# Opening three weight units by token halves at five norm borders of a two-layer encoder step

## The chip, the cores and the metric

The kernel runs on one core of one Trainium2 chip. The metric is the device time of one execution in microseconds (us), the lower the better; the median over three executions is compared.

## The reference, cut to what matters

Two request groups (512 prompt tokens and 64 sample tokens, 576 together) pass through two layers with the same weights. Every sub-layer is wrapped in two norms:

```python
def rmsnorm(x, g):
    y = xf * lax.rsqrt(jnp.mean(xf * xf, axis=-1, keepdims=True) + EPS)
    return y * g

for l in range(DEPTH):
    h = rmsnorm(x, norm_pre[l, 0])
    x = x + 0.5 * rmsnorm(swiglu(h, ffn1_gu[l], ffn1_down[l]), norm_post[l, 0])
    h = rmsnorm(x, norm_pre[l, 1])
    # three token mixers from one input projection h @ w_in[l], then one output projection
    x = x + rmsnorm(mix, norm_post[l, 1])
    h = rmsnorm(x, norm_pre[l, 2])
    x = x + rmsnorm(memory_attention(h, ...), norm_post[l, 2])
    h = rmsnorm(x, norm_pre[l, 3])
    x = x + 0.5 * rmsnorm(swiglu(h, ffn2_gu[l], ffn2_down[l]), norm_post[l, 3])
```

A border here is the place where one sub-layer ends and the next begins: the output's post-norm, the addition to x, and the pre-norm of what follows. There are eight pre-norms, numbered pn 0 to 7 (4 for each layer).

## The kernel before, in words

Activations lie feature-major: 128 features on the partitions, 8 feature tiles (KD), 576 tokens along the free axis, in two halves of 288 (HT). The weights come as units, one per 128 output features: 8 (or 11 in the down projection) weight blocks of 128x128, which SyncE loads (`load`, L329) into one of three slots (NW = 3, unit u in slot u % 3). The load of unit u waits for the products of unit u - 3. ScalarE then rounds a unit to its high part (`split`, L969), VectorE subtracts to get the low part (`split`, L1399), and TensorE forms three products for each block (high by high, low by high, high by low) in a reduced float32 format; it waits for the low part with `wlo_r`. The activations h have a high part (ScalarE, L982) and a low part (VectorE, L1407) as well.

The pre-norm is not applied to h before the products. The gain is folded into h, and the factor 1/rms of each token (`rinv`) is multiplied into a unit's result when it leaves PSUM. The sum of squares over the features comes from TensorE: a product of a matrix of ones with the squares, in full float32 (`pre_sum`, L424), 8 products for one half of the tokens, one after each feature tile.

At a border VectorE works through the update of x by token halves (`update`, L1461, L1470, L1407: scale y, add to x, low part of h; per feature tile and half), and ScalarE follows with the high part and the square (`pre_piece`, L982, L984, L988). Between the tiles both have other jobs, given as a table `beside` of index (half times 8 plus tile) and job: the split of the next unit, a root, and so on. `upcoming(u)` is the split of unit u. TensorE's side is `opening` (L378 products): in an opening after the first, unit a (the first of the new phase) takes the first half tile by tile as h arrives, with a sum product behind each tile; then unit a+1 takes the first half; then unit a the second half, gated tile by tile; then unit a+1 the second half. For the second half the squares are stored (`second_home`), VectorE adds the eight to one (`add_second`, L1427 and L1428), and TensorE sums that one with a single product (`pre_sum_second`, L429) in unit a+2, which runs over all tokens. The split of unit a+2 stands at index 15 of ScalarE's table (L1090, L1372) and behind the update on VectorE.

Five borders use this opening: pn 1 and 5 into the input projection (IN), pn 3 and 7 into the second feed-forward (F2), pn 4 into the first feed-forward of layer 1 (F1). The opening of pn 0 (F1 of layer 0) is of another form, and the border before memory attention (pn 2 and 6) has its own code.

In a feed-forward, gate and up units alternate. `wide_unit` (L405, L407) computes them over 1,152 columns (high and low part of h side by side) into three PSUM banks of two sets, PW. Units a and a+1 of an opening lie in the PSUM pair PL instead. The results are taken in `pair(n)`: gate by rinv (L1492 for n = 0), SiLU on ScalarE (L1057), up by rinv (L1502), their product (L1505), its high part (ScalarE, L1064) and low part (L1508), with the splits of units a+2n+2 and a+2n+3 between. In the input projection the result tiles leave with L1724 and L1727.

Each engine runs its instructions in the order written; there is no other scheduling.

Of the kernel before, what the change touches and what calls it, by code (L numbers as in the profile page):

```python
# [104 lines left out]

NW = 3
HALF = [slice(0, HT), slice(HT, T)]
# [8 lines left out]
def hybrid_trunk(nc, i, o):  # L116
    ctx = ExitStack()
    with ctx:
# [55 lines left out]
        sqh = [place(f"sqh{n}", [P, KD, HT], F32, G + w_) for n, w_ in enumerate((19456, 4608))]  # L174
        xtok = place("xtok", [P, NCH + 1, D], F32, G)
# [52 lines left out]
        PW = [PS[:, 2 + 3 * n:5 + 3 * n, :] for n in range(2)]  # L228
# [7 lines left out]
        w_l = [sem(f"w_loaded{s}") for s in range(NW)]  # L236
# [45 lines left out]
        rawu = lambda s, c: raw[:, s, c]  # L282
        whi = lambda s, c: w_hi[:, s, c]
        wlo = lambda s, c: w_lo[:, s, c]
# [30 lines left out]
        def _(sp):  # L315
# [9 lines left out]
            def load(u, kt, src):  # L325

                if u >= NW:
                    sp.wait_ge(unit_d, u - NW + 1)
                sp.dma_start(raw[:, u % NW, 0:kt * P].rearrange("p (k m) -> p k m", k=kt), src).then_inc(w_l[u % NW], 16)  # L329
# [27 lines left out]
        def _(pe):  # L357
# [13 lines left out]
            def pieces(ws, slot, h, k, hi, lo, k0, first, last, gate=None):  # L371

                for n, (a, b) in enumerate(((0, 0), (1, 0), (0, 1))):
# [4 lines left out]
                    m = mm(PL[slot][:, h, 0:HT], wt(ws)(a, k), (hi, lo)[b][:, k0 + k, HALF[h]],  # L378
# [3 lines left out]
            def unit(u, slot, ws, hi, lo, kt=KD, k0=0, first=True, last=True, middle=None, order=None):  # L382
# [3 lines left out]
                for k in order or range(kt):  # L386
                    if middle and k in middle:
                        middle[k]()
                    for a, b in ((0, 0), (1, 0), (0, 1)):
                        for h in range(2):  # L390
                            m = mm(PL[slot][:, h, 0:HT], wt(ws)(a, k), (hi, lo)[b][:, k0 + k, HALF[h]],  # L391
                                   start=(first and n == 0), stop=(last and n == 3 * kt - 1))
                        n += 1
# [26 lines left out]
            def pre_sum(pn, h, k):  # L420
# [3 lines left out]
                mm(PX[0][:, h, 0:HT], ones, sqp[:, piece(pn, h, k) % 4, :], start=(k == 0), stop=(k == KD - 1)).then_inc(qsq_d, 1)  # L424

            def pre_sum_second(pn):

                pe.wait_ge(qadd_r, pn)
                mm(PX[0][:, 1, 0:HT], ones, second_home(pn)[:, 0, :], start=True, stop=True).then_inc(qsq_d, 1)  # L429

            def close(pn, units, hi, lo, kt):

                for h in range(2):
                    for s, (u, k0) in enumerate(units):
                        if h == 0:
                            pe.wait_ge(wlo_r, u + 1)
                        for k in range(kt):
                            m = pieces(u % NW, 1, h, k, hi, lo, k0, s == 0 and k == 0, s == len(units) - 1 and k == kt - 1)
# [9 lines left out]
            def close_two(pn, a, t, hi, lo):  # L448

                for h in range(2):  # L450
                    for s in range(2):
# [4 lines left out]
                        for k in range(KD):  # L456
                            m = pieces(u % NW, s, h, k, hi, lo, 0, k == 0, k == KD - 1)
# [5 lines left out]
            def opening(pn, a, t):  # L463

                pe.wait_ge(wlo_r, a + 1)
                if pn == 0:
# [8 lines left out]
                    pe.wait_ge(wlo_r, a + 2)  # L475
# [3 lines left out]
                    m.then_inc(unit_d, 1)  # L479
                    return  # L480
                pe.wait_ge(tile_e, t - 1)
                for h in range(2):
                    for k in range(KD):
                        m = pieces(a % NW, 0, h, k, h_hi, h_lo, 0, k == 0, k == KD - 1, gate=upto(pn, h, k))
                        if h == 1 and k == KD - 1:
                            m.then_inc(unit_d, 1)
                        if h == 0 and k == 1:
                            if (pn - 1) % 4 == 2:
                                post_begin(pn - 1, 1)
                            post_sum(pn - 1, 1)  # L490
                        if h == 0:
                            pre_sum(pn, h, k)
                    if h == 0:
                        pe.wait_ge(half_e, pn)
                        pe.wait_ge(wlo_r, a + 2)
                    else:
                        pe.wait_ge(tile_e, t)
                    for k in range(KD):
                        m = pieces((a + 1) % NW, 1, h, k, h_hi, h_lo, 0, k == 0, k == KD - 1)
# [1546 lines left out]
```

## Time and profile before

| what | value |
|---|---|
| median of 3 executions | 2857.54 us (2855.26 to 2858.48) |
| profiled execution's own time | 2854.48 us |
| its span, first to last instruction | 2852.7 us |
| granted TensorE clock, mean | 0.990 of full |
| TensorE matmul busy | 2767.0 us (97%) |
| TensorE weight load busy | 2578.0 us (90%) |
| VectorE busy | 1502.9 us (53%) |
| ScalarE busy | 1065.7 us (37%) |
| GpSimd busy | 107.1 us (4%) |
| chain that ended last | TensorE 89%, VectorE 7%, ScalarE 2%, DMA 1%, issue 1% |

The busy share says how long an engine had something in work; a matmul that is pipelined behind another counts as busy. The chain is followed back from the last instruction, at each step to what released it. In the names below, PE is TensorE, DVE VectorE, ACT ScalarE.

### The profile page before, as it was taken

The numbers are of one execution on the slowest core, as the hardware profiler recorded it, in microseconds if no ns is written. First come the engines' busy times: TensorE is split into PE (matmuls) and PEld (weight loads), VectorE is DVE, ScalarE is ACT, GpSimd is POOL, SyncE is SP. The second block draws the span as 40 slices with busy tenths as digits, with TensorE's granted clock in tenths as the row PEclk, the third lists the DMA queues.
The fourth block names the chain that finished last, engine by engine and source line by source line (L and its number), as shares of the span: only waits on it lengthen the run. The fifth ranks groups of instructions, "written<-read, shape, count | busy, mean of one in ns | idle before, by whom it ended". The sixth has DMA issues, their size and how long they took to land.

```text
span 2852.7 us, 44015 instructions
## 1 busy us (share of the span) xinstructions
PE 2767.0 (97%) x18888; PEld 2578.0 (90%) x18888; DVE 1502.9 (53%) x2058; ACT 1065.7 (37%) x1567; POOL 107.1 (4%) x126
## 2 busy tenths in 40 slices
PE   8999999998999999999999999999989999999997
PEld 7999999997988889999989999999869888999996
DVE  5555326757563465552365552366576546555423
ACT  4333324325453343332243332242264434333322
POOL 0000000001100100000000000000001001000000
PEclk9999999999999999999999999999999999999998
DMA  3222332222233222322222322222223232222321
GB/s 109 85 81 81 91 87 61 68 73 81 89 98 101 70 67 81 87 87 82 77 74 81 88 86 82 77 75 60 76 78 104 89 89 67 82 85 84 88 82 63
DMA packets 420901, 233.07 MB, mean 82 GB/s; under 512 B 7124, under 2 KB 415736, under 8 KB 420760
## 3 DMA queue, kind: packets, MB, share of 16 engines
q1 hardware_dynamic: 414544, 210.33, 25.3%
q0 software_dynamic: 5984, 20.59, 2.2%
q8 instruction: 111, 1.82, 0.3%
q14 instruction: 30, 0.25, 0.0%
q10 hardware_dynamic: 232, 0.08, 0.0%
HBM read 219.44 MB, written 11.54 MB: 81 GB/s over the span
## 4 chain that ended last, share of the span: by engine, by line
PE 89%; DVE 7%; ACT 2%; DMA 1%; issue 1%; ACTq 0%; POOL 0%; DVEq 0%; POOLq 0%
PE PS L405 36%; PE PS L391 20%; PE PS L407 18%; PE PS L378 4%; PE PS L365 3%; PE PS L869 1%; DVE y_two L1461 1%; PE PS L587 1%; DVE x L1470 1%; PE PS L896 1%; DVE at_w L1774 1%; DVE h_two L1407 1%; DVE w_lo L1399 1%; DMA raw<-in_w_out_dram 1%; ACT w_hi L969 1%
## 5 line engine op out<-in xcount | busy, mean ns | idle before, releaser
L405 PE MATMUL PS<-h_two,w_hi 128*128 128x288 f32 (+2 forms) x4032 | 923.6, 337 | 4.4 <-DVE ut L1502 4.4
L1399 DVE TENSOR_TENSOR w_lo<-raw,w_hi 128x1024 fp32r<-128x1024 f32 (+1 forms) x372 | 489.2, 1315 | 648.1 <-ACT w_hi L969 645.6
L969 ACT ACTIVATE w_hi<-raw 128x1024 fp32r<-128x1024 f32 (+1 forms) x372 | 413.0, 1110 | 564.8 <-DMA raw<-in_ffn_down_dram 264.1
L405 PEld LDWEIGHTS PS<-h_two,w_hi 128*128 128x128 f32 x4032 | 605.7, 188 | 5.4 <-DVE ut L1502 5.1
L407 PE MATMUL PS<-h_two,w_lo 128*128 128x288 f32 x2688 | 571.4, 294 | 0.0
L407 PEld LDWEIGHTS PS<-h_two,w_lo 128*128 128x128 f32 x2688 | 471.5, 188 | 58.4
L405 PE MATMUL PS<-a_two,w_hi 128*128 128x288 f32 (+2 forms) x1848 | 422.8, 337 | 0.0
L391 PE MATMUL PS<-h_two,w_hi 128*128 128x288 f32 x2048 | 382.3, 300 | 0.0
L391 PEld LDWEIGHTS PS<-h_two,w_hi 128*128 128x128 f32 x2048 | 305.3, 189 | 4.9 <-issue 2.3
L405 PEld LDWEIGHTS PS<-a_two,w_hi 128*128 128x128 f32 x1848 | 277.5, 188 | 0.0
L407 PE MATMUL PS<-a_two,w_lo 128*128 128x288 f32 x1232 | 261.9, 294 | 0.0
L407 PEld LDWEIGHTS PS<-a_two,w_lo 128*128 128x128 f32 x1232 | 216.2, 188 | 26.7
L391 PE MATMUL PS<-h_two,w_lo 128*128 128x288 f32 x1024 | 218.6, 295 | 0.0
L977 ACT ACTIVATE sq<-PS 128x576 f32<-128x576 f32 x168 | 109.4, 651 | 216.9 <-PE PS L407 216.9
L391 PEld LDWEIGHTS PS<-h_two,w_lo 128*128 128x128 f32 x1024 | 164.5, 188 | 0.0
L1064 ACT ACTIVATE a_two<-ut 128x576 f32 (+1 forms) x88 | 60.4, 686 | 230.8 <-DVE ut L1505 230.8
L1927 POOL TENSOR_TENSOR acc<-acc,sq 128x576 f32<-128x576 f32 x46 | 65.7, 1429 | 1839.4 <-ACT sq L1004 1662.8
L1057 ACT ACTIVATE sg<-gt 128x576 f32<-128x576 f32 x88 | 60.4, 686 | 145.2 <-DVE gt L1489 140.5
L378 PE MATMUL PS<-h_two,w_hi 128*128 128x288 f32 x384 | 101.5, 337 | 12.8 <-DVE h_two L1407 12.0
L1508 DVE TENSOR_TENSOR a_two<-ut,a_two 128x576 f32 (+1 forms) x88 | 66.7, 758 | 87.9 <-ACT a_two L1064 87.9
L1436 DVE TENSOR_TENSOR ut<-PS,sq 128x576 f32<-128x576 f32 x84 | 63.6, 757 | 65.4 <-ACT sq L977 65.4
L1436 DVE TENSOR_TENSOR gt<-PS,sq 128x576 f32<-128x576 f32 x84 | 63.5, 756 | 60.4 <-ACT sq L977 60.3
(330 smaller groups left out, 3415.0 us busy)
## 6 DMA issues: line engine op xcount, KB each, us to landing
raw<-in_ffn_gu_dram SPq DMA_DIRECT2D x176, 512.0 KB, 3.8
raw<-in_ffn_down_dram SPq DMA_DIRECT2D x64, 704.0 KB, 4.5
raw<-in_w_in_dram SPq DMA_DIRECT2D x52, 512.0 KB, 3.9
raw<-in_w_out_dram SPq DMA_DIRECT2D x16, 512.0 KB, 3.7
raw<-in_w_mk_dram SPq DMA_DIRECT2D x16, 512.0 KB, 3.5
raw<-in_w_mv_dram SPq DMA_DIRECT2D x16, 512.0 KB, 3.6
raw<-in_w_mq_dram SPq DMA_DIRECT2D x16, 512.0 KB, 3.6
raw<-in_w_mo_dram SPq DMA_DIRECT2D x16, 512.0 KB, 3.6
```

What stands on the lines that cost most here:

```text
L365: m = mm(out, lhs(a, k), rhs(b, k), start=(first and n == 0), stop=(last and n == 3 * kt - 1))
L378: m = mm(PL[slot][:, h, 0:HT], wt(ws)(a, k), (hi, lo)[b][:, k0 + k, HALF[h]], start=(first and n == 0), stop=(last and n == 2))
L391: m = mm(PL[slot][:, h, 0:HT], wt(ws)(a, k), (hi, lo)[b][:, k0 + k, HALF[h]], start=(first and n == 0), stop=(last and n == 3 * kt - 1))
L405: mm(PW[slot][:, j, 0:c1 - c0], wt(ws)(0, k), row[:, c0:c1], start=begin, stop=end and j == 2, skip_group_check=True)
L407: m = mm(PW[slot][:, j, 0:HT], wt(ws)(1, k), row[:, HALF[j]], start=False, stop=end, skip_group_check=True)
L969: A(whi(c % NW, slice(0, words)), rawu(c % NW, slice(0, words)), ACT.Copy).then_inc(whi_r, 1)
L977: A(to, flat(PS[:, 3 + 3 * slot:5 + 3 * slot, :])[:, HT:HT + T], ACT.Copy).then_inc(part_r, 1)
L1057: A(sg[:, :], gt[:, :], ACT.Silu).then_inc(sg_r, 1)
L1399: TT(wlo(c % NW, w_), rawu(c % NW, w_), f32(whi(c % NW, w_)), ALU.subtract).then_inc(wlo_r, 1)
L1436: return TT(halves(out), PW[slot][:, 0:2, 0:HT], halves(part), ALU.add)
L1508: TT(a_lo[:, at, :], ut[:, :].rearrange(o1, o=1), f32(a_hi[:, at, :]), ALU.subtract).then_inc(alo_r, 1)
L1927: nc.gpsimd.tensor_tensor(acc[:, :], acc[:, :], sq[:, m % 2, :], ALU.add).then_inc(acc_r, 1)
```

## The change

- **Opening.** Unit a+2 joins the opening by halves. Order on TensorE: unit a first half with the 8 sums; units a+1 and a+2 first half; then the second half in steps with a lag of 3: step k does tile k of unit a, and from k = 3 on tile k-3 of units a+1 and a+2 and a float32 sum product of tile k-3's squares. `add_second` and the single product go at these borders; they stay at pn 2 and 6.
- **PSUM.** Unit a lies in PX[0] (banks 0 and 1), a+1 in PL[0], a+2 in PL[1]; the sums move to PX[1]; the two wide sets PW become banks 0 to 2 and 3 to 5.
- **Splits.** The split of unit a+2 moves from index 15 to index 10 of ScalarE's table, and on VectorE from behind the update to index 11. Behind the update stands the split of unit a+3.
- **A fourth weight slot** for unit a+3 of F1, IN and F2 alone: its load waits for the products of unit a-1 and not of unit a.
- **Feed-forward.** TensorE's loop starts at unit a+3, after the first half's root. In `pair(0)` both splits go; `pair(1)` takes the gate of unit a+2 from PL[1] without a partial sum; pairs 1 to 3 are unrolled, the loop has 5 turns for 6. At pn 0 units a+1 and a+2 run by halves, ungated.

```diff
+FOURTH = [unit_base(0, phase) + 3 for phase in ("F1", "IN", "F2")]
+slot_of = lambda u: NW if u % UNITS in FOURTH else u % NW
+        S3 = [PX[0], PL[0], PL[1]]
-        PW = [PS[:, 2 + 3 * n:5 + 3 * n, :] for n in range(2)]
+        PW = [PS[:, 3 * n:3 * n + 3, :] for n in range(2)]
+        sums_of = lambda pn: PX[0] if pn % 4 == 2 else PX[1]
             def load(u, kt, src):
-                if u >= NW:
+                if slot_of(u) == NW:
+                    if u > NW:
+                        sp.wait_ge(unit_d, u - NW)
+                elif u >= NW:
                     sp.wait_ge(unit_d, u - NW + 1)
             def opening(pn, a, t):
...
                 pe.wait_ge(tile_e, t - 1)
-                for h in range(2):
-                    for k in range(KD):
-                        m = pieces(a % NW, 0, h, k, h_hi, h_lo, 0, k == 0, k == KD - 1, gate=upto(pn, h, k))
...
-                    for k in range(KD):
-                        m = pieces((a + 1) % NW, 1, h, k, h_hi, h_lo, 0, k == 0, k == KD - 1)
+                for k in range(KD):
+                    pieces(a % NW, 0, 0, k, h_hi, h_lo, 0, k == 0, k == KD - 1, gate=upto(pn, 0, k))
...
+                    pre_sum(pn, 0, k)
+                for n in (1, 2):
+                    pe.wait_ge(wlo_r, a + n + 1)
+                    if n == 2:
+                        pe.wait_ge(half_e, pn)
+                    for k in range(KD):
+                        other(n, 0, k)
+                lag = 3
+                for k in range(KD + lag):
+                    if k < KD:
+                        m = pieces(a % NW, 0, 1, k, h_hi, h_lo, 0, k == 0, k == KD - 1, gate=upto(pn, 1, k))
+                        if k == KD - 1:
+                            m.then_inc(unit_d, 1)
+                    if k == lag:
+                        pe.wait_ge(tile_e, t)
+                    if k >= lag:
+                        for n in (1, 2):
+                            m = other(n, 1, k - lag)
+                            if k == KD + lag - 1:
+                                m.then_inc(unit_d, 1)
+                        pe.wait_ge(qsq_r, upto(pn, 1, k - lag))
+                        q = mm(sums_of(pn)[:, 1, 0:HT], ones, second_home(pn)[:, k - lag, :], start=(k == lag), stop=(k == KD + lag - 1))
+                        if k == KD + lag - 1:
+                            q.then_inc(qsq_d, 1)
             def ffn(l, pu, pd, pn, f):
                 opening(pn, a, t)
-                for n in range(6):
-                    pe.wait_ge(tile_e, t + 1 + n)
-                    wide_unit(a + 2 + n, n % 2, (a + 2 + n) % NW, h_two, middle={1: lambda: pre_sum_second(pn)} if pn and n == 0 else None)
+                pe.wait_ge(rs_r, 2 * pn + 1)
+                for n in range(3, 8):
+                    pe.wait_ge(tile_e, t + (n - 2 if n < 5 else n - 1))
+                    wide_unit(a + n, (n - 3) % 2, slot_of(a + n), h_two)
 # ScalarE, at the five borders (indices 3 to 5 and 9 as before):
-                    9: lambda: pre_root(pn + 1, 0), 15: lambda: upcoming(e + 2),
-                    16: lambda: (raw_tile(..., e, 0), pre_root(pn + 1, 1))})
+                    9: lambda: pre_root(pn + 1, 0), 10: lambda: upcoming(e + 2),
+                    16: lambda: (upcoming(e + 3), raw_tile(..., e), pre_root(pn + 1, 1))})
 # ScalarE, pair(n) of the feed-forward:
-                    act.wait_ge(gt_r, turn * 3 + (KF * f + n + 1))
+                    if n == 1:
+                        act.wait_ge(tile_e, t + 3)
+                    else:
+                        act.wait_ge(gt_r, turn * 3 + ((KF - 1) * f + max(n, 1)))
                     A(sg[:, :], gt[:, :], ACT.Silu).then_inc(sg_r, 1)
-                    split(a + 2 * n + 3, words, turn)
                     if n:
+                        split(a + 2 * n + 3, words, turn)
 # VectorE:
-                update(pn, 0.5, {4: lambda: last_y(pn, 1), 6: lambda: upcoming(e + 1), 7: lambda: post_root(pn, 1)})
-                upcoming(e + 2)
-                add_second(pn + 1)
+                update(pn, 0.5, {4: lambda: last_y(pn, 1), 6: lambda: upcoming(e + 1), 7: lambda: post_root(pn, 1), 11: lambda: upcoming(e + 2)})
+                upcoming(e + 3)
                 pre_root(pn + 1, 0)
                 pre_root(pn + 1, 1)
 # VectorE, pair(0): gate from sg, up from PL[0], no split; pair(1): split(a+4), gate from PL[1], split(a+5), ...
```

## Rows read from the trace of the kernel before

**Rows 1.** Waits of TensorE over the whole run: engine, waiting line, releaser: us, times, longest.

```profile
PE PS L378 <- DVE h_two L1407: 12.0, 23, 1.1
PE PS L405 <- DVE ut L1502: 4.4, 3, 1.5
```

**Rows 2.** Chain that ended last, in order of time: start us, us, what.

```profile
442.55 0.48 PE PS L418 x2
...
740.56 6.38 PE PS L391 x48
...
1869.48 5.12 PE PS L378 x25
```

**Rows 3.** Timeline of TensorE, border into IN, layer 0: start us, us, what, idle before.

```profile
451.27 0.29 PE L378 MATMUL PS<-h_two,w_hi 128*128 128x288 f32 x1
...
459.64 0.43 PE L378 MATMUL PS<-h_two,w_hi 128*128 128x288 f32 x2
...
466.76 0.54 PE L378 MATMUL PS<-h_two,w_hi 128*128 128x288 f32 x2 [0.49 <-DVE h_two L1407]
...
471.69 0.42 PE L391 MATMUL PS<-h_two,w_hi 128*128 128x288 f32 x2
```

**Rows 4.** Timeline of ScalarE, the same border.

```profile
462.56 0.43 ACT L984 ACTIVATE sqh<-x 128x288 f32<-128x288 f32 x1
462.89 0.52 ACT L982 ACTIVATE h_two<-x,par 128x288 fp32r<-128x288 f32 x1
...
467.88 1.04 ACT L969 ACTIVATE w_hi<-raw 128x1024 fp32r<-128x1024 f32 x1
```

**Rows 5.** Timeline of VectorE, the same border.

```profile
462.69 0.52 DVE L1407 SCALAR_TENSOR_TENSOR h_two<-x,par,h_two 128x288 fp32r<-128x288 f32 x1
...
468.96 1.23 DVE L1399 TENSOR_TENSOR w_lo<-raw,w_hi 128x1024 fp32r<-128x1024 f32 x1 [0.77 <-ACT w_hi L969]
470.10 2.14 DVE L1427 TENSOR_TENSOR sqh<-sqh 128x1152 f32<-128x1152 f32 x2
...
479.16 0.76 DVE L1727 SCALAR_TENSOR_TENSOR proj<-PS,rinv 128x576 f32<-128x576 f32 x1 [0.46 <-PE PS L391]
```

**Rows 6.** Timeline of TensorE at the three borders into a feed-forward (pn 3, 4, 7).

```profile
993.51 0.37 PE L378 MATMUL PS<-h_two,w_hi 128*128 128x288 f32 x1
...
1005.16 0.42 PE L378 MATMUL PS<-h_two,w_hi 128*128 128x288 f32 x2
...
1026.78 0.79 PE L405 MATMUL PS<-h_two,w_hi 128*128 128x288 f32 x3 [1.46 <-DVE ut L1502]
...
1425.01 0.29 PE L378 MATMUL PS<-h_two,w_hi 128*128 128x288 f32 x1
...
1454.28 0.79 PE L405 MATMUL PS<-h_two,w_hi 128*128 128x288 f32 x3 [1.47 <-DVE ut L1502]
...
2393.75 0.37 PE L378 MATMUL PS<-h_two,w_hi 128*128 128x288 f32 x1
...
2426.32 0.80 PE L405 MATMUL PS<-h_two,w_hi 128*128 128x288 f32 x3 [1.50 <-DVE ut L1502]
```

**Rows 7.** Timeline of ScalarE and VectorE behind the second root at pn 4.

```profile
1448.31 1.28 ACT L1047 ACT_TABLE_LOAD   x1
...
1449.87 0.76 DVE L1492 TENSOR_TENSOR gt<-sg,rinv 128x576 f32<-128x576 f32 x1
...
1455.05 0.69 ACT L1064 ACTIVATE a_two<-ut 128x576 fp32r<-128x576 f32 x1 [2.75 <-DVE ut L1505]
```

**Rows 8.** Timeline of TensorE and VectorE, border into IN, layer 1.

```profile
1852.50 0.29 PE L378 MATMUL PS<-h_two,w_hi 128*128 128x288 f32 x1
...
1881.50 0.76 DVE L1727 SCALAR_TENSOR_TENSOR proj<-PS,rinv 128x576 f32<-128x576 f32 x1 [0.47 <-PE PS L391]
```

**Rows 9.** Windows there: from:to, length, busy of PE, PEld, DVE, ACT, POOL, then granted clock, DMA share, GB/s.

```profile
1870.00:1872.00 2.00, 2.00 (x10) 2.00 (x10) 1.81 (x2) 0.69 (x2) 0.00 (x0) 0.50 0.28 76
1872.00:1874.00 2.00, 2.00 (x13) 2.00 (x13) 1.93 (x4) 0.00 (x0) 0.00 (x0) 0.74 0.65 195
```

**Rows 10.** All weight loads: time from issue to landing.

```profile
DMA to landing us min/median/max: 3.3/3.8/10.8
```

More of the change, by code:

```diff
@@ L106 @@
 NW = 3
+FOURTH = [unit_base(0, phase) + 3 for phase in ("F1", "IN", "F2")]
+slot_of = lambda u: NW if u % UNITS in FOURTH else u % NW
+loads_of = lambda u: sum(slot_of(v) == slot_of(u) for v in range(u + 1))
 HALF = [slice(0, HT), slice(HT, T)]
@@ L377, in pieces, with unit @@
                         pe.wait_ge(lo_r, gate)
-                    m = mm(PL[slot][:, h, 0:HT], wt(ws)(a, k), (hi, lo)[b][:, k0 + k, HALF[h]],
+                    m = mm(S3[slot][:, h, 0:HT], wt(ws)(a, k), (hi, lo)[b][:, k0 + k, HALF[h]],
                            start=(first and n == 0), stop=(last and n == 2))
                 return m
-            def unit(u, slot, ws, hi, lo, kt=KD, k0=0, first=True, last=True, middle=None, order=None):
+            def unit(u, out, ws, hi, lo, kt=KD, k0=0, first=True, last=True, middle=None, order=None):
                 pe.wait_ge(wlo_r, u + 1)
@@ L549, in _ @@
                 opening(pn, a, t)
-                for m in range(2, NHG):
-                    pe.wait_ge(tile_e, t + m - 1)
-                    unit(a + m, m % 2, (a + m) % NW, h_hi, h_lo, middle={1: lambda: pre_sum_second(pn)} if m == 2 else None)
+                for m in range(3, NHG):
+                    pe.wait_ge(tile_e, t + m - 2)
+                    unit(a + m, in_slot(m), slot_of(a + m), h_hi, h_lo)
                 def i_rows():
@@ L714, in _ @@
                     pe.wait_ge(tile_e, t + m - 1)
[L715 removed]
+                    unit(a + m, in_slot(m), (a + m) % NW, h_hi, h_lo, middle=beside)
                 def turn(n):
@@ L927, in _ @@
                     u = a + 2 * m + 1
-                    unit(u, X_SLOT["Q", m], u % NW, h_hi, h_lo, middle=beside)
+                    unit(u, PL[X_SLOT["Q", m]], u % NW, h_hi, h_lo, middle=beside)
                 def last_attended():
@@ L1064, in pair @@
                     A(a_hi[:, at, :], ut[:, :].rearrange("p (o t) -> p o t", o=1), ACT.Copy).then_inc(ahi_r, 1)
-                pair(0)
-                with act.Fori(0, 6) as r:
-                    for n in range(1, 4):
+                for n in range(4):
+                    pair(n)
+                with act.Fori(0, 5) as r:
+                    for n in range(4, 7):
                         pair(n, turn=r)
@@ L1512, in ffn @@
                     setup()
-                with v.Fori(0, 6) as r:
-                    for n in range(1, 4):
+                for n in range(1, 4):
+                    pair(n)
+                with v.Fori(0, 5) as r:
+                    for n in range(4, 7):
                         pair(n, turn=r)
```

155 lines of the change are left out of this document (77 added, 78 removed).

## The prediction

> **What bounds the kernel now.** I read the busy table first: TensorE is at work for 97% of the span and the chain of waits runs through it for 89%, so time is lost or won only as work of TensorE or as its idle time. The waits of TensorE say where it idles because of the borders: 12.0 us in 23 waits for the low part of h, and 4.4 us in 3 waits for the up tile of a feed-forward's first pair [rows 1]. There are five borders that the change touches in earnest, so what it can win there is small: about 3 us a border at most, if nothing comes in its place.
>
> Two prices of TensorE are needed. A unit of 48 products of 288 columns takes 6.38 us, 0.133 us a product, and one float32 sum product of 288 columns, which the trace shows as two instructions, takes 0.48 us [rows 2]. A feed-forward's wide unit has the same number of columns and I take 6.3 us for it: below 6.38 by a rounding that does not matter here.
>
> The timeline of TensorE at the border into IN (layer 0) gives the shape of a border. The first product of unit a is at 451.27, unit a+1 starts its first half at 459.64, the second half of unit a waits tile by tile (466.76 is one of these waits), and unit a+2 starts at 471.69 [rows 3]. VectorE takes the tile of unit a+2 at 479.16, directly behind TensorE [rows 5], so unit a+3 starts at 479.1: 27.85 us after the start of the border. Of these, 144 products are 19.1 us and ten sums 4.8 us, so idle time is about 3.9 us. I measure each border by the start of a later unit from now on.
>
> **What the change adds: seven sum products a border.** The second half had one sum, and now has eight: 7 by 0.48 = 3.4 us of TensorE for each border, 17 us for five. The three adds that go from VectorE took 2.14 us for two and about half a us for the third [rows 5]. TensorE hardly waited for them: unit a+2 ran on its first tile while they ran. They therefore buy almost nothing by themselves. The added sums cost nothing only if they fall into waits. I check that by the pace. In the second half VectorE delivers a tile of h in 1.17 us (the wait at 466.76 is one of a series at this distance). A step of TensorE with units a, a+1, a+2 and a sum is 9 by 0.133 + 0.48 = 1.68 us, slower than VectorE. So the waits of the second half go, and the sums lie on TensorE's own path. Bounds: all eight sums in waits would make the term 0, none 3.4 us a border; the pace rows are near to none, and I take 3.4.
>
> **What it moves: the split of unit a+2.** TensorE now needs the low part of unit a+2's weights when unit a+1 has done its first half. At IN this is 459.64 + 24 by 0.133 = 462.8. When is it ready? ScalarE's job at index 10 comes behind the piece of index 10, whose square starts at 462.56, and in place of the next piece at 462.89 [rows 4]. The split takes 1.04 us there [rows 4]: 463.93. VectorE reaches its index 11 behind the low part that starts at 462.69, at 463.1, waits for ScalarE, and takes 1.23 us [rows 5]: 465.2. TensorE stands for 465.2 - 462.8 = 2.4 us. Queued behind that wait on TensorE is everything, the second half too; on VectorE the wait of 0.8 us and the 1.2 us of work put off the rest of the second half, which TensorE no longer needs so early. The weights themselves are not late: the load was issued when the last unit of the old phase ended and 3.8 us is the median to landing [rows 10].
>
> From 465.2 on: first half of a+2, 24 by 0.133 = 3.2; three steps of unit a alone, 1.2; five full steps of 1.68, 8.4; three steps without unit a, 6 by 0.133 + 0.48 = 1.28 each, 3.8. By then h is always ahead (VectorE's last low part would be at about 470). Unit a+3 starts at 465.2 + 16.6 = 481.8, 30.55 us after the start of the border, against 27.85 before: **+2.7 us**. The same sum from the other side: 3.4 us of sums, and idle time from 3.9 to 3.2. In these steps the waits for squares and for PSUM cost nothing; the squares are a lag of three tiles old, and bank pair PX[0] is free since the old phase.
>
> IN of layer 1 has the same stretch (start at 1852.50) but unit a+2 is done at 1881.46 [rows 8], 28.96 us, because the clock was at the lower level there, below. Against 30.55 this is **+1.6 us** if the clock stays up.
>
> **The three borders into a feed-forward.** Here I compare the start of unit a+4. Before, unit a+3 started at 1026.78, 1454.28 and 2426.32, with borders that began at 993.51, 1425.01 and 2393.75 [rows 6]; add 6.3 us for unit a+3: 39.6, 35.6 and 38.9 us. After, pn 4 runs as IN does, so its last sum ends 30.55 us after the start. At pn 3 unit a ends its first half at 1005.16 [rows 6], 11.65 us after the start. The split of a+2 comes 5.6 us behind that point as at IN (465.2 - 459.6), then again 16.6 us: 33.85 us. The same for pn 7.
>
> The wait for the up tile (1.5 us) goes, because unit a+3 has a PSUM set of its own and its weights are split. What is late next is the split of unit a+4. It stands behind the whole of the first pair on ScalarE. From the last sum S: two roots' instructions of ScalarE about 1.0 us, the table load 1.28 us beside VectorE's three Newton steps, gate by rinv starting 2.6 us after S (1449.87 against about 1447.3 for the end of the sum) and taking 0.76 [rows 7], up by rinv another 0.76, their product after SiLU to 4.9, the high part 0.69 [rows 7] to 5.65, ScalarE's split 1.04 to 6.7, VectorE's split 1.23 to 8.0. Unit a+3 ends at S + 6.3. So a **new wait of 1.7 us** replaces the old one of 1.5. Unit a+4 starts 8.0 us after S: 41.85, 38.55 and 41.85 us from the start, against 39.6, 35.6 and 38.9: **+2.2, +2.9 and +2.9 us**. Unit a+5 has its split at S + 11.7 and is wanted at S + 14.3, so nothing follows.
>
> **The loads.** Units a+1 and a+2 now end together, 0.4 us apart, and so the loads of a+4 and a+5 are issued together, about 0.9 us before S. At IN the first lands by the median at S + 2.9, ScalarE splits to 4.0, VectorE has three tiles to take out first (to S + 4.8) and splits to S + 6.0; wanted at S + 6.4. That is hidden by 0.4 us. If the two loads shared the engines evenly, the first would land about 2 us later, S + 4.9, split at S + 7.2, for 0.8 us at each IN border; in the feed-forward pair a_hi is in front of the split anyway. I take 0 and keep 1.6 us for the range. The Trainium skill, "DMA: Bandwidth & Descriptors", Queues, rings and completion order, says that on each DMA engine descriptors are consumed in ring order; by that the first load would not suffer from the second and the term is 0, by even sharing it would be 1.6 us. No row here shows two loads issued that close.
>
> The fourth slot's load moves ahead to the start of the border, where one other load is under way, and SyncE passes no load that was ready earlier. pn 0, the unrolled pairs and the loop with one turn fewer: the roots are long done at pn 0 and the wide units become halves of the same columns, so 0, between -1 and +1 us.
>
> **The clock.** In the second half of the border pn 5 the granted clock went to 0.50 of full, which is the level of 1.2 GHz, for some 3.5 us [rows 9], behind the waits for h; 25 products took 5.12 us there [rows 2] and not 3.3: 1.8 us. It also fell at pn 3, hidden for the larger part by the chain of adds, and not at pn 1, 4 and 7 with the same waits. After the change idle time of about the same sum comes in one stretch of 2.4 us. Between none and five falls at 1.8 us that is 0 to 9 us; the rate of before (two of five) is 3.6, and since the steps after the stall are dense I take one fall, 1.8 us. The Trainium skill, "TensorE: Matmul & The Clock Gate", Part 1, puts it that "the default state is throttled, and activity releases the throttle"; by that a longer empty stretch speaks for more falls, and five would put 7 us on my sum. Of the rows of before only two borders of five agree with it.
>
> **Sum.** 2.7 + 1.6 + 2.2 + 2.9 + 2.9 = 12.3 us, with the clock 14 us. Against the profiled execution's 2854.48 us this gives 2868.5. That execution lies 3.1 us under the median of the three, 2857.54; the forecast for the median is 2857.54 + 14, rounded to 2871 us.
>
> **Rivals.**
> (1) *Not slower: the split is in time.* If the low part of unit a+2 were ready when unit a+1 has done its first half (from 462.8 at IN), the 2.4 us go at all five borders, 12 us: 12.3 - 12 = 0.3 us, with the clock 2 us, 2858 to 2860 us. It decides at one point: the split has to start on ScalarE 2.4 us earlier, or TensorE's first half to last that much longer. For it: VectorE and ScalarE have short pauses in the first half. Against it: index 10 is fixed in the order, and the rows give ScalarE as busy up to 462.89.
> (2) *Not slower either: the sums fall into waits.* If VectorE's second half, put off by the wait and split of 2 us, became slower than TensorE's steps, the 3.4 us would be paid back: 14 - 17 = -3, 2854.5 us. For it: h was the last to come before. Against it: 1.68 against 1.17 us a tile, and TensorE starts its second half 5 us later than before.
> (3) *Slower still.* The loads share (1.6 us) and the clock falls at four or five borders (5 to 7 us more): 2876 to 2880 us.
> (4) *Much faster,* (1) and (2) together, -15 us, 2843 us.
>
> **How the numbers follow.** A difference of under 0.2% (5.7 us) can't be told from no change here. Forecast (2865 to 2876): 0.70. Rival (1): 0.12, counted as the same. Rival (2): 0.04, the same. Rival (3): 0.09, slower. Rival (4) and anything else that is faster: 0.05. Slower 0.79, same 0.16, faster 0.05. The range of 8 in 10 is 2861 to 2877 us; it leaves out most of (1), (2) and (4) below and the top of (3) above.
>
> **What would show it.** In the trace after: at each of the five borders a wait of TensorE of 2.2 to 2.6 us for the low weights (VectorE's split) before the first half of unit a+2; no waits for h in the second half, whose steps are 1.68 us apart; 16 sums of 0.48 us at each border; at three borders a wait for the split of unit a+4 of 1.5 to 2 us and none for the up tile; unit a+3 of IN 30 to 31 us after the first product. I am wrong if TensorE does not stand before unit a+2, if waits for h remain in the second half, or if the clock is low at four or five borders.

## The result, and the profile after

The changed kernel is slower: median 2874.07 us (2871.35 to 2877.4, four executions) against 2856.4 us (2852.41 to 2858.48, four executions) of the kernel before, a ratio of 1.0064, 95% interval 1.0051 to 1.0077, +17.7 us. The forecast was 2871 us, in a range of 2861 to 2877. The profiled execution took 2877.4 us with a span of 2875.5, 22.8 us over the span before; mean granted clock 0.988.

TensorE is still at work for 97%, 18 us more than before, and VectorE has 15 us less. From the page after (busy us, share, instructions):

```profile
PE 2785.1 (97%) x18990; PEld 2596.5 (90%) x18990; DVE 1487.8 (52%) x2039; ACT 1064.4 (37%) x1563; POOL 107.2 (4%) x126
```

The waits of TensorE after, to be held against [rows 1] (engine, line, releaser: us, times, longest). L396 are the products of an opening, L423 those of a wide unit, L1443 VectorE's split of weights, L1451 the low part of h:

```profile
PE PS L396 <- DVE w_lo L1443: 13.3, 7, 2.6
...
PE PS L396 <- DVE h_two L1451: 5.7, 8, 1.1
PE PS L423 <- DVE w_lo L1443: 5.1, 3, 1.7
```

The waits for h are down from 12.0 us in 23 to 5.7 in 8, and those for the up tile (4.4 us) are gone. In their place stand 13.3 us for the split of unit a+2 and 5.1 us for the split of unit a+4. So the listed waits add up to 24.1 us against 16.4, and TensorE's idle time in the whole span (span less busy time) to 90.4 us against 85.7. To that come seven sums a border.

Timeline of TensorE at the border into IN, layer 0, after, against [rows 3] (start us, us, what, idle before). The border begins at 452.45; L536 are the second half's sums, L409 is unit a+3:

```profile
452.45 0.29 PE L396 MATMUL PS<-h_two,w_hi 128*128 128x288 f32 x1
...
463.59 0.29 PE L396 MATMUL PS<-h_two,w_hi 128*128 128x288 f32 x1
466.44 0.40 PE L396 MATMUL PS<-h_two,w_hi 128*128 128x288 f32 x1 [2.56 <-DVE w_lo L1443]
...
473.64 0.65 PE L536 MATMUL PS<-sqh,cst 128*128 128x288 f32 x2
...
475.32 0.65 PE L536 MATMUL PS<-sqh,cst 128*128 128x288 f32 x2
...
476.99 0.65 PE L536 MATMUL PS<-sqh,cst 128*128 128x288 f32 x2
...
484.17 0.65 PE L536 MATMUL PS<-sqh,cst 128*128 128x288 f32 x2
484.44 0.64 PE L409 MATMUL PS<-h_two,w_hi 128*128 128x288 f32 x2
```

TensorE ends the first half of a+1, stands 2.56 us, then goes on to the last sum without a stop; at none of the five borders is there a wait of 0.15 us or more between the one for the split and unit a+3. The full steps are 1.68 us apart (473.64, 475.32, 476.99). VectorE has in its timeline there what it waited for, as against [rows 5]:

```profile
465.16 1.23 DVE L1443 TENSOR_TENSOR w_lo<-raw,w_hi 128x1024 fp32r<-128x1024 f32 x1 [0.76 <-ACT w_hi L1008]
```

Behind the stall the clock fell. Windows of the same stretch, and of the border pn 4, where it did not (from:to, length, busy of PE, PEld, DVE, ACT, POOL, then granted clock, DMA share, GB/s; [rows 9] has the level of 0.50 before):

```profile
467.00:469.00 2.00, 2.00 (x13) 2.00 (x12) 2.00 (x6) 1.55 (x4) 0.00 (x0) 0.68 0.00 0
469.00:471.00 2.00, 2.00 (x10) 2.00 (x10) 1.83 (x6) 1.70 (x5) 0.00 (x0) 0.50 0.00 0
1446.00:1448.00 2.00, 2.00 (x18) 2.00 (x17) 2.00 (x6) 1.49 (x4) 0.00 (x0) 1.00 0.00 0
```

The price is read in the chain of waits after (start us, us, what), where the same 42 products (24 of unit a+2's first half, 18 of the second half up to its first sum) follow the stall at every border: 5.82 us at pn 4, 7.36 to 7.38 us at the four others, so a fall costs 1.5 to 1.6 us.

```profile
466.44 7.37 PE PS L396 x42
...
1013.21 7.38 PE PS L396 x42
...
1445.50 5.82 PE PS L396 x42
...
1876.23 7.37 PE PS L396 x42
...
2425.57 7.36 PE PS L396 x42
```

At the three borders into a feed-forward, unit a+4 waits for its split (timeline of TensorE after, pn 3, 4, 7):

```profile
1039.62 0.77 PE L423 MATMUL PS<-h_two,w_hi 128*128 128x288 f32 x3 [1.72 <-DVE w_lo L1443]
...
1470.35 0.76 PE L423 MATMUL PS<-h_two,w_hi 128*128 128x288 f32 x3 [1.71 <-DVE w_lo L1443]
...
2451.97 0.76 PE L423 MATMUL PS<-h_two,w_hi 128*128 128x288 f32 x3 [1.72 <-DVE w_lo L1443]
```

### The profile page after: what moved, and what is told of

Same layout as the page of the kernel before. It is cut to its first block, busy times and chain, and to the rows that moved or that the text cites. A ratio compares the mean times of both kernels' runs of the same rounds, so it can differ in the third digit from the quotient of the medians.

```text
span 2875.5 us, 44080 instructions
## 1 busy us (share of the span) xinstructions
PE 2785.1 (97%) x18990; PEld 2596.5 (90%) x18990; DVE 1487.8 (52%) x2039; ACT 1064.4 (37%) x1563; POOL 107.2 (4%) x126
## 4 chain that ended last, share of the span: by engine, by line
PE 89%; DVE 6%; ACT 3%; DMA 1%; issue 1%; ACTq 0%; POOL 0%; DVEq 0%; POOLq 0%
PE PS L423 35%; PE PS L409 19%; PE PS L425 17%; PE PS L396 6%; PE PS L383 2%; PE PS L908 1%; DVE w_lo L1443 1%; PE PS L626 1%; PE PS L935 1%; DVE y_two L1505 1%; DVE x L1514 1%; DVE at_w L1823 1%; DMA raw<-in_w_out_dram 1%; ACT w_hi L1008 1%; PE PS L536 1%
## 5 line engine op out<-in xcount | busy, mean ns | idle before, releaser
L423 PE MATMUL PS<-h_two,w_hi 128*128 128x288 f32 (+2 forms) x3936 | 903.8, 338 | 5.1 <-DVE w_lo L1443 5.1
L1443 DVE TENSOR_TENSOR w_lo<-raw,w_hi 128x1024 fp32r<-128x1024 f32 (+1 forms) x372 | 489.3, 1316 | 646.5 <-ACT w_hi L1008 643.8
L423 PEld LDWEIGHTS PS<-h_two,w_hi 128*128 128x128 f32 x3936 | 590.0, 188 | 6.1 <-issue 5.8
L425 PE MATMUL PS<-h_two,w_lo 128*128 128x288 f32 x2624 | 557.3, 294 | 0.0
L425 PEld LDWEIGHTS PS<-h_two,w_lo 128*128 128x128 f32 x2624 | 462.8, 189 | 57.1
L423 PE MATMUL PS<-a_two,w_hi 128*128 128x288 f32 (+2 forms) x1848 | 423.9, 338 | 0.0
L409 PE MATMUL PS<-h_two,w_hi 128*128 128x288 f32 x1984 | 370.8, 300 | 0.0
L409 PEld LDWEIGHTS PS<-h_two,w_hi 128*128 128x128 f32 x1984 | 295.8, 189 | 4.9 <-issue 2.3
L423 PEld LDWEIGHTS PS<-a_two,w_hi 128*128 128x128 f32 x1848 | 276.9, 188 | 0.0
L409 PE MATMUL PS<-h_two,w_lo 128*128 128x288 f32 x992 | 211.8, 295 | 0.0
L396 PE MATMUL PS<-h_two,w_hi 128*128 128x288 f32 x576 | 153.4, 337 | 18.5 <-DVE w_lo L1443 12.8
L409 PEld LDWEIGHTS PS<-h_two,w_lo 128*128 128x128 f32 x992 | 159.4, 188 | 0.0
L396 PEld LDWEIGHTS PS<-h_two,w_hi 128*128 128x128 f32 x576 | 101.6, 197 | 27.9 <-DVE w_lo L1443 13.9
```

Source lines behind the costliest of these rows:

```text
L396: m = mm(S3[slot][:, h, 0:HT], wt(ws)(a, k), (hi, lo)[b][:, k0 + k, HALF[h]], start=(first and n == 0), stop=(last and n == 2))
L409: m = mm(out[:, h, 0:HT], wt(ws)(a, k), (hi, lo)[b][:, k0 + k, HALF[h]], start=(first and n == 0), stop=(last and n == 3 * kt - 1))
L423: mm(PW[slot][:, j, 0:c1 - c0], wt(ws)(0, k), row[:, c0:c1], start=begin, stop=end and j == 2, skip_group_check=True)
L425: m = mm(PW[slot][:, j, 0:HT], wt(ws)(1, k), row[:, HALF[j]], start=False, stop=end, skip_group_check=True)
L1443: TT(wlo(slot_of(c), w_), rawu(slot_of(c), w_), f32(whi(slot_of(c), w_)), ALU.subtract).then_inc(wlo_r, 1)
```

## The experiments

Kernels between two headings ran on one chip, beside the kernel before; "before" in each part is the median on that chip.

### The stall and the sums (before: 2854.27 us)

**The changed kernel again**, unedited, as the base of this part.

> The changed kernel once more, as the base of the others on this chip: 2874 us, 17 to 18 us over the kernel before. The clock falls to half in the second half of three to five of the five borders, behind the wait of 2.6 us for the split of unit a+2.

2876.94 us, ratio 1.0087 (1.0065 to 1.0109), +22.7 us. Waits as above. In its profile the clock fell at three borders (pn 1, 3, 7), not four.

**The split of unit a+2 earlier.**

```diff
-   9: lambda: pre_root(pn + 1, 0), 10: lambda: upcoming(e + 2),   # ScalarE
+   9: lambda: pre_root(pn + 1, 0), 7: lambda: upcoming(e + 2),
-   7: lambda: post_root(pn, 1), 11: lambda: upcoming(e + 2)})     # VectorE
+   7: lambda: post_root(pn, 1), 9: lambda: upcoming(e + 2)})
```

> The split of unit a+2 goes from index 10 to 7 on ScalarE and from 11 to 9 on VectorE; all else as in the changed kernel. Theory (the wait costs its length, and the clock falls because of the wait): the five waits of 2.6 us go (-13 us) and the four clock falls of 1.8 us with them (-7 us), 2854 us, the time of the kernel before. Rival A (the falls come from the pace of the sums and the earlier waits for h, and stay): 2861 us. Rival B (VectorE's second half, put off by the earlier split, is late instead and TensorE waits for h): 2868 us or more, with waits for h in the second half.

2857.59 us, ratio 1.0018 (1.0005 to 1.003), 19.4 us under the changed kernel. Its waits of TensorE keep the split of unit a+4 and almost nothing of a+2's:

```profile
PE PS L423 <- DVE w_lo L1443: 5.1, 3, 1.7
...
PE PS L396 <- DVE w_lo L1443: 0.5, 2, 0.3
```

In its chain the first halves of units a+1 and a+2 and the first 18 products of the second half, 66 in all, run at the border into IN at the 0.133 us of [rows 2], with no fall; nor was there one at the other four borders. The profiled execution was the fastest of the twelve (2851.32 us):

```profile
459.38 8.71 PE PS L396 x66
```

Unit a+3 starts 27.6 us after the border does (in the changed kernel 30.4 where the clock stayed up, 32.0 with a fall). So the stall, with the clock falls behind it, is worth 19 us of the 22.7 that the change lost on this chip.

**The stall filled.** TensorE does 18 products that nothing reads while it would wait, so the split comes no earlier and only the idle time is gone.

```diff
 for n in (1, 2):
+    if n == 2:
+        for j in range(18):
+            mm(PS[:, 3, 0:HT], whi((a + 1) % NW, ...), h_hi[:, j % KD, HALF[0]], start=True, stop=True)
     pe.wait_ge(wlo_r, a + n + 1)
```

> 18 products of 288 columns that nobody reads (unit a+1's high weights by the first half of h, into a free bank) stand ahead of TensorE's wait for unit a+2's low weights: 2.4 us of work in the wait of 2.6 us. Theory (the idle stretch makes the clock fall): the falls go at the borders and the time drops by four times 1.8 us, to 2867 us. Rival (the falls have another cause): 2874 us. If the fill were longer than the wait it would cost, not gain.

2869.01 us, ratio 1.0058 (1.0041 to 1.0075), 7.9 us under the changed kernel. Timeline of TensorE in it: 18 products where the stall was, a wait of 0.19 us left.

```profile
462.59 2.54 PE L517 MATMUL PS<-h_two,w_hi 128*128 128x288 f32 x18
...
465.31 0.40 PE L396 MATMUL PS<-h_two,w_hi 128*128 128x288 f32 x1 [0.19 <-DVE w_lo L1446]
```

In its chain the 42 products behind take 5.82 or 5.83 us at all five borders; this is the first:

```profile
465.31 5.83 PE PS L396 x42
```

The useful work starts no earlier (unit a+3 starts 30.5 us after the border does at pn 1, as at pn 4 of the changed kernel, where no fall was), yet 7.9 us come back, with an error of some 6 us by the spread of the six executions of each. With the same second half and the same wait for the data, the idle stretch itself causes the falls. Three to four falls of 1.5 to 1.6 us make 5 to 6 of the 7.9 us.

**One sum for eight.** Only the last of the second half's sum products is issued.

```diff
-    pe.wait_ge(qsq_r, upto(pn, 1, k - lag))
-    q = mm(sums_of(pn)[:, 1, 0:HT], ones, second_home(pn)[:, k - lag, :], start=(k == lag), stop=(k == KD + lag - 1))
     if k == KD + lag - 1:
+        pe.wait_ge(qsq_r, upto(pn, 1, k - lag))
+        q = mm(sums_of(pn)[:, 1, 0:HT], ones, second_home(pn)[:, k - lag, :], start=True, stop=True)
         q.then_inc(qsq_d, 1)
```

> Seven of the eight sum products of the second half are left out at the five borders (the root of the second half then comes from the last tile's squares alone); the waits stay. Theory (the sums lie on TensorE's own path): 35 products by 0.48 us, -17 us, 2857 us. Rival (they fall into waits for h in part): -17 us times the share that is not hidden; wholly hidden would leave 2874 us.

2859.24 us, ratio 1.0022 (1.001 to 1.0034), 17.7 us under the changed kernel, with the stalls as they were (13.3 us in 7). 35 sums of 0.48 us are 17 us. Border by border it is plainer: at pn 4, with the clock up in both, unit a+3 starts 27.1 us after the border does and not 30.45, which is the seven sums of 0.48 us. None of the added sums lay in a wait.

The same stalls brought only two falls here, at pn 1 and 3. In its chain 96 products follow the stall without a sum between them, in 14.57 us at pn 1 and 3 and in 13.02 or 13.03 at the three others; here pn 1 and 4:

```profile
464.58 14.57 PE PS L396 x96
...
1438.76 13.02 PE PS L396 x96
```

### What each piece is worth (before: 2849.75 us)

**The split of unit a+2 in its old places**, index 15 on ScalarE and behind the update on VectorE, with the new order on TensorE.

```diff
-   9: lambda: pre_root(pn + 1, 0), 10: lambda: upcoming(e + 2),
+   9: lambda: pre_root(pn + 1, 0), 15: lambda: upcoming(e + 2),
-   7: lambda: post_root(pn, 1), 11: lambda: upcoming(e + 2)})
+   7: lambda: post_root(pn, 1)})
+upcoming(e + 2)
```

> The changed kernel with the split of unit a+2 back at index 15 of ScalarE and behind the update of VectorE, as in the kernel before. Theory (TensorE's start of unit a+2 follows the split one to one): ready at 470.2 and not 465.2 us on the time scale of the border into IN, 5.0 us more at each of five borders, 25 us over the changed kernel, and a clock fall at every border: 2900 us. Rival (the chain of h sets the end and the place of the split matters little): under 2885 us.

2906.48 us, ratio 1.0201 (1.0185 to 1.0218), +56.7 us. In its waits the split of a+2 costs 38.2 us; in its windows of the border into IN, where the stall of 7.54 us ends at 469.12, the clock is down by its middle and still at 0.50 five microseconds behind its end:

```profile
PE PS L396 <- DVE w_lo L1443: 38.2, 7, 7.5
```

```profile
466.00:468.00 2.00, 0.00 (x0) 0.00 (x0) 1.07 (x3) 2.00 (x5) 0.00 (x0) 0.50 0.00 0
...
472.00:474.00 2.00, 2.00 (x10) 2.00 (x10) 0.00 (x0) 0.00 (x0) 0.00 (x0) 0.50 0.00 0
474.00:476.00 2.00, 2.00 (x14) 2.00 (x13) 0.00 (x0) 0.00 (x0) 0.00 (x0) 0.78 0.00 0
```

The clock fell at all five borders. The low clock lasted 10.2 us at pn 1 and 3 and 6.8 us at the three others, of it some 4 to 6 us behind the stall; with the short stall it lasted 3.4, all of it behind. Against the changed kernel's +22.7, measured on the other chip, this is 34 us more: 25 are the stalls' own growth (38.2 against 13.3). Of the 9 that remain the low clock has 6: from its first product to unit a+3 each border takes 1.7 to 2.7 us more than the one with the stall filled plus the 5.0 us by which this stall is longer, 11 us in all, where the changed kernel's three falls cost 5. The rest may be the step from one chip to the other. I had reckoned with some 46 us over before, so the longer stall cost more than my sum.

**VectorE's adds left out of the kernel before** at the five borders (one add of 8 columns stays, to release the product).

```diff
+if pn % 4 == 2:
     for n in (4, 2):
         link(TT(to[:, 0:n, :], to[:, 0:n, :], to[:, n:2 * n, :], ALU.add))
-TT(to[:, 0, :], to[:, 0, :], to[:, 1, :], ALU.add).then_inc(qadd_r, 1)
+TT(to[:, 0, 0:8], to[:, 0, 0:8], to[:, 1, 0:8], ALU.add).then_inc(qadd_r, 1)
```

> The kernel before with VectorE's three adds of the second half's squares left out at the five borders but for one of 8 columns (the single sum product then takes one tile's squares and not the sum of eight): the most that taking the adds from VectorE can bring. Theory: TensorE waits 0.2 to 0.3 us for them and has the sum product at a fixed place, so 5 times 0.3 us, -1 to -2 us, 2853 us. Rival (the root comes 2.5 us earlier, and the wait of 1.5 us for the up tile goes at three borders): -5 to -6 us, 2849 us.

2847.63 us, ratio 0.9993 (0.9984 to 1.0001), -2.1 us: no difference that can be told. All that the change could win by sparing VectorE is within this. Its profile has the waits for h of the kernel before (12.0 us in 23), but the clock fell at none of the five borders; the kernel before had two falls. The wait for the up tile stays as in [rows 1]:

```profile
PE PS L405 <- DVE ut L1503: 4.4, 3, 1.5
```

**The earlier split, with VectorE's adds back.** The three units by halves stay; the eight sums go, and the single product goes ahead of the last three steps.

```diff
+    if k == KD:
+        pre_sum_second(pn)
-    pe.wait_ge(qsq_r, upto(pn, 1, k - lag))
-    q = mm(sums_of(pn)[:, 1, 0:HT], ones, second_home(pn)[:, k - lag, :], ...)
...
+    add_second(pn + 1)      # VectorE, behind the update, ahead of the split of a+3
     upcoming(e + 3)
```

> Three units by halves with the split in time (index 7 and 9), but VectorE adds the eight squares again and TensorE sums them with one product, ahead of the last three steps. Theory: against the run with the split in time 35 products by 0.48 us go (-17 us), and the wait for the split of unit a+4 (1.7 us at three borders) goes too because the root comes 2.4 us before the last step: -22 us, 2835 us, 20 us under the kernel before. Rival (VectorE's adds and splits come too late and TensorE waits for the sum or for unit a+3): at most -10 us, 2847 us.

2838.14 us, ratio 0.9961 (0.9949 to 0.9973), -11.6 us and not -20. The borders did what was expected: unit a+3 starts 24.5 us after the border at pn 1, 4 and 5 (27.6 with the eight sums), and in the chain at pn 4 there is no stop between the first half's last sum and the feed-forward:

```profile
1422.18 13.52 PE PS L396 x102
1435.70 0.48 PE PS L447 x2
1436.19 2.40 PE PS L396 x18
```

**The split of unit a+4 earlier** (on the kernel with the earlier split of a+2): in the first pair it goes behind SiLU on ScalarE and behind the up tile on VectorE, and no longer behind the pair's high part.

```diff
 # pair(n)
+if n == 0:
+    split(a + 4, words, turn)    # behind SiLU; on VectorE behind the up tile
...
-split(a + 2 * n + 2, words, turn)
+if n > 1:
+    split(a + 2 * n + 2, words, turn)
```

> The run with the split in time, and the split of unit a+4 moved ahead in the feed-forward's first pair, behind SiLU on ScalarE and behind the up tile on VectorE. Theory: three waits of 1.7 us go, -5 us, 2852.5 us. Rival (the up tile's product is then late and the wait moves to unit a+5): 2857.5 us.

2847.64 us, ratio 0.9992 (0.9984 to 1.0001), against 1.0018 without it on the other chip: 7 us, with an error of some 4. The wait of 5.1 us is down to 0.6, which is the 5 us that were expected:

```profile
PE PS L423 <- DVE w_lo L1444: 0.6, 3, 0.2
```

### Where the rest of the gain went (before: 2852.66 us)

The kernel with the adds back had no wait behind the first half of a border, but the tiles of its feed-forwards took longer. A wide unit's tile (5 products, 1,728 columns) takes either 787 or 793 ns, for hundreds of tiles on end, which over the 482 tiles of a feed-forward is 3.2 us. Timelines of TensorE in the middle of the feed-forward of pn 4, of the kernel with the adds back and of the one below with a short wait; what counts is the distance of the starts, 0.795 on average and 0.785:

```profile
1500.14 0.69 PE L423 MATMUL PS<-h_two,w_hi 128*128 128x288 f32 x3
...
1500.94 0.69 PE L423 MATMUL PS<-h_two,w_hi 128*128 128x288 f32 x3
...
1501.73 0.69 PE L423 MATMUL PS<-h_two,w_hi 128*128 128x288 f32 x3
```

```profile
1499.82 0.68 PE L423 MATMUL PS<-h_two,w_hi 128*128 128x288 f32 x3
...
1500.61 0.68 PE L423 MATMUL PS<-h_two,w_hi 128*128 128x288 f32 x3
...
1501.39 0.69 PE L423 MATMUL PS<-h_two,w_hi 128*128 128x288 f32 x3
```

(The two values are means over a whole feed-forward; three starts read to 10 ns only show the direction.) The kernel before had the slow pace in one feed-forward of four, the kernel with the split in time too, the one with the adds back in three. Two slow feed-forwards more are 6.4 us of the 8 that the gain fell short of.

**The same kernel again**, as the base.

> The best version so far once more, as the base of the two others: 10 to 14 us under the kernel before, about 2838 us. In its profile the wide units of three feed-forwards ran at 793.3 ns a tile and not at 786.7; if that pace is drawn anew in every run, this profile shows another pattern.

2838.59 us, ratio 0.9952 (0.9939 to 0.9964), -14.1 us; slow pace in all four.

**Three weight slots.**

```diff
-FOURTH = [unit_base(0, phase) + 3 for phase in ("F1", "IN", "F2")]
+FOURTH = []
```

> The best version without the fourth weight slot: the load of unit a+3 waits for unit a again. Theory: unit a is done 21.1 us after the start of the border into IN, the load lands 3.8 us later, the two splits take 2.3 us, ready at 27.2 us where TensorE wants it at 24.4: 2.8 us at each of five borders, 14 us, and up to 3 us more in the feed-forwards, whose root stands behind that split on ScalarE: 2855 us. Rival (ScalarE and VectorE catch up and the slot was not needed): 2838 us.

2859.35 us, ratio 1.0027 (1.0017 to 1.0038), 20.8 us over the base, where 14 to 17 were expected. The unit a+3 is late instead, and the clock fell at all five borders (waits of TensorE; L1456 is the last instruction of the root, behind the late split on VectorE):

```profile
PE PS L423 <- DVE rinv L1456: 11.5, 3, 3.9
...
PE PS L409 <- DVE w_lo L1440: 5.3, 2, 2.9
```

The fourth slot is needed by this order; it is why the split of unit a+3 does not become the next stall.

**A short wait ahead of the feed-forward.** TensorE waits for the second root, which is ready a little after the opening, and not for the first, which is long done.

```diff
-pe.wait_ge(rs_r, 2 * pn + 1)
+pe.wait_ge(rs_r, 2 * pn + 2)
```

> The best version, but TensorE waits for the root of the second half (and not of the first) before unit a+3 of a feed-forward: a short idle gap, 0.3 to 1 us, at four feed-forwards. Theory A (a gap at the start of a feed-forward brings the faster pace of 786.7 ns a tile): up to 3.3 us less in each feed-forward whose pace was slow, less the gap, 2830 us. Theory B (the pace is drawn whatever the gap): 2839 to 2842 us.

2831.47 us, ratio 0.9924 (0.9911 to 0.9938), 7.1 us under the base, by an added wait. Timeline at pn 4 and the three waits:

```profile
1439.93 0.80 PE L423 MATMUL PS<-h_two,w_hi 128*128 128x288 f32 x3 [0.23 <-DVE rinv L1456]
```

```profile
PE PS L423 <- DVE rinv L1456: 0.7, 3, 0.2
```

The pace was fast in the three feed-forwards that have the wait, slow in the one of pn 0 that has none. 3 by 3.2 us less 0.7 us makes 8.9; 7.1 was measured.

### The wait at pn 0 too (before: 2851.83 us)

```diff
+if pn == 0:
+    pe.wait_ge(tile_e, t + 3)
```

> The version with the short gaps, and one more gap at the first feed-forward (pn 0), whose pace was 793.3 ns a tile in every profile so far: TensorE waits there until the gate tile of unit a+2 has left PSUM, about 0.8 us. Theory (a gap directly ahead of the first wide unit brings the faster pace): 786.7 ns in the first feed-forward too, 3.3 us less for a gap of 0.8, 2.5 us under the version without it, 0.990 to 0.992 of the kernel before. Rival (the first feed-forward is slow for another reason): 0.8 us more than the version without it.

2830.34 us, ratio 0.9922 (0.9909 to 0.9936), fast pace in all four feed-forwards, but the wait was 1.5 us there. It can't be told apart from the kernel with three waits. Both are the best versions found, 0.76 and 0.78% under the kernel before, some 21 us.

## Why the prediction was right

**The stall before unit a+2.** Foretold 2.4 us, 11.5 us after the border starts; it is 2.56, and begins 11.4 us after. Its release was foretold 13.9 us after the start and is there. The rival "the split is in time" decided at this point, and the run with the split moved shows both that it was a matter of three places in ScalarE's table and two in VectorE's, and its price: 0.3 to 2 us over the kernel before was forecast for it, 3.3 measured, between 1.4 and 8.6 by the interval.

**The sums.** Foretold 3.4 us a border, 17 in all; taking them away gave 17.7 in the time and 3.3 us at the border pn 4. The pace argument (1.68 against 1.17 us a tile) held: steps 1.68 us apart, 8 waits for h left of 23, and none of them in the second half of a border. The rival "sums fall into waits" is out.

**The adds buy almost nothing.** -2.1 us, within the error.

**The border's length.** 30.55 us foretold from the start to unit a+3. At pn 4, where the clock stayed up, it is 30.4; at pn 1 and 5 it is 32.0, the fall on top. At pn 3 and 7, 33.85 was foretold and 35.3 measured, again by the fall.

**Unit a+4.** New wait of 1.7 us foretold, 1.71 to 1.72 measured, three times.

**The clock was the term that was mis-sized.** I took one fall, 1.8 us. The profiled execution had four (pn 1, 3, 5, 7), the second one three, and the run with one sum, with the same stalls, two; each costs 1.5 to 1.6 us. The text named this as a way to be wrong ("if the clock is low at four or five borders"), and it came. The mistake was to take the dense steps behind the stall as protection and to go by the rate of before, which was that of one execution: the run without the adds has the same waits and no fall. Before, the idle time of a second half was in pieces of half a us; after, it was in one piece of 2.56. Filled with products, it let no clock fall. The rule of the Trainium skill that the prediction weighed ("TensorE: Matmul & The Clock Gate", Part 1: the throttled state is the default and activity lifts it) is borne out by four of these five borders and by the falls at all five with the 7.5 us stall; it told more than the rate did. It does not say that a single stall this short is enough, and at pn 4 it was not.

**Loads and pn 0.** No wait for a load came at these borders, so the term 0 stands. The trace after also shows how two loads fare that are issued 0.4 us apart, as at ten places of these borders: the first landed 3.9 to 4.2 us after its issue (once 4.85), where the median of [rows 10] is 3.8, and the second 5.1 to 6.1 us after its own. Even sharing, by which the first would land about 2 us later, is out.

**The sum.** From profile to profile: 12.3 us of forecast terms, four falls 6.2, one more feed-forward at the slow pace 3.2, a later start of the run 1.2 (first product of the run's first opening at 28.29 us, before at 27.12) make 22.9, against 22.8 measured. Against that the forecast of 14 us was low by 8.8: 4.4 for the falls, 3.2 for the pace, 1.2 for the start. The difference of the medians is 17.7 us on that chip, 3.7 over the forecast, and 22.7 on the second chip. So the mechanism was right, and that the number lies well inside the range is in part luck: 22.7 us over 2857.54 would be 2880, above its top of 2877. Whether the change has a part in the slow pace stays open (last section).

## What to carry to other kernels

When TensorE's order is made denser, list for each unit when its weights are wanted and when their split is ready: unit a+2 here was wanted 9 us earlier after the border's start (11.4 for 20.4), of which 1.5 us had been slack, and its split came 5 us earlier; the 2.5 us that were missing, with the clock behind them, were 19 of the 22.7 us lost. Work taken from an engine with slack (VectorE, 53%) and given to the one that is the bound costs its full price unless it falls into a wait that the profile shows and that is still there after the rest of the change. Price one idle stretch of TensorE of some 2.5 us at its length plus 1.5 us of low clock, which came in 9 of 15 cases here.

## What the runs showed of the hardware that was not expected

**A clock fall after one short stall.** 2.56 us of idle time brought 3.4 us at the granted clock of 0.50 at nine of fifteen borders. All profiles of this case together:

| idle time of TensorE at a border | profiles | borders with a fall |
|---|---|---|
| one wait of 7.5 us | late split | 5 of 5 |
| one wait of 2.45 to 3.9 us | three slots | 5 of 5 |
| one wait of 2.56 us | changed kernel twice, one sum | 4, 3 and 2 of 5 |
| three waits of 0.3 to 0.5 us in the second half | before, without the adds | 2 and 0 of 5 |
| no wait above 0.25 us from the second half of unit a to unit a+3 | the seven others | 0 of 35 |

In all of them the first half of unit a has waits for h as well, up to 1.15 us each at pn 3 and 7. And the one wait of 1.5 to 1.7 us that eight of the kernels' profiles have in the first wide units of a feed-forward brought no fall in 24 cases. Why the same wait brought a fall at one border and none at another is not shown.

**Two paces of the same products.** 787 or 793 ns for a wide unit's tile, constant over hundreds of tiles. Products of other units took about 800 ns for the same number of columns in every run. In all 13 profiles without a wait at pn 0 that feed-forward was slow; in the one with it, fast. Of ten feed-forwards that began right behind a wait of at least 0.2 us nine were fast. The exception had one of the three long waits (3.68 us, three slots). Of six with no wait at all ahead (the two runs with the adds back) one was fast from its second unit on, the others slow.

But a wait does not always bring the fast pace. In six profiles (changed kernel twice, split in time, one sum, filled stall, late split) the wait of 1.7 us stands one unit later. Ahead of it the tiles of unit a+3 were fast in all 18 cases; behind it the pace turned slow in 7 of them. Here it turns, in the second profile of the changed kernel; the starts are 0.787 us apart on average ahead of the wait and 0.793 behind:

```profile
1034.87 0.69 PE L423 MATMUL PS<-h_two,w_hi 128*128 128x288 f32 x3
1035.66 0.68 PE L423 MATMUL PS<-h_two,w_hi 128*128 128x288 f32 x3
1038.33 0.76 PE L423 MATMUL PS<-h_two,w_hi 128*128 128x288 f32 x3 [1.72 <-DVE w_lo L1443]
...
1047.91 0.69 PE L423 MATMUL PS<-h_two,w_hi 128*128 128x288 f32 x3
1048.70 0.69 PE L423 MATMUL PS<-h_two,w_hi 128*128 128x288 f32 x3
```

The kernel before and the one without the adds, which have a wait of 1.5 us there, stayed fast in all six. Inside a feed-forward the pace changed eight times in all, always from one unit to the next: seven times behind the 1.7 us wait and once from slow to fast in the run with the adds back. What decides it was not found, and 7 of 18 against none of 6 is too little to say that the change makes it worse. Removing the last idle time gave back part of the gain in this way. Whether the pace also makes the spread between executions of one kernel is not shown, as only one of them has a trace; each feed-forward is worth 3.2 us.
